# Earlier state loads, histories between channels, later head transposes and a result buffer in a hybrid decoder layer

## The diff under test

Four things are done. The load of the sample states of heads 0 and 1 becomes a unit of its own (`s0in`) behind the last `uh` unit. The four `hists` units of block 0 move from behind the delta steps into the dense list, one behind each channel group of the Conformer convolution. In blocks 1 to 3 the transposes of the last tile's heads (`otail`) are taken out of the steps and come after the fourth dense unit behind the last step. And `fin` writes y into two buffers of their own (`xa`, which lie in the memory of the feed-forward part's `uniC`), so the load of x waits for y to be computed and no longer for its store; a result with t of 2 or more waits for the store of t - 2.

```diff
--- before.py
+++ after.py
@@ -110,7 +110,10 @@
 
 def beside_first(b):
 
-    out = [("z", b, c) for c in range(4)] + [("confhist", b)] + [("glu", b, k) for k in range(4)] + [("uh", b, c) for c in range(11)] + [("cconv", b, k, g) for k in range(4) for g in range(4)] + [("ln", b, piece, 0) for piece in range(5)]
+    out = [("z", b, c) for c in range(4)] + [("confhist", b)] + [("glu", b, k) for k in range(4)] + [("uh", b, c) for c in range(11)] + [("s0in", b)]
+    for k in range(4):
+        out += [("cconv", b, k, g) for g in range(4)] + [("hists", b, 0, 0) if k == 0 else ("hists", b, 1, k - 1)]
+    out += [("ln", b, piece, 0) for piece in range(5)]
     return [(mix_cols(u), [u]) for u in out] + [(40, us) for us in norm_units(b + 1)]
 
 
@@ -219,20 +222,25 @@
         if b == LASTP:
             steps += [[("histp", b, kind, g)] for kind in range(2) for g in range((1, 3)[kind])]
         if b == 0:
-            steps += [[("hists", b, kind, g)] for kind in range(2) for g in range((1, 3)[kind])]
             dense = beside_first(b)
         else:
             dense = ffn_units(b - 1, norm_units(b + 1) if b < LASTB else [])
+        if b:
+            steps.remove([("otail", b, nt - 1)])
         total = sum(cols for cols, us in dense)
         put, done = 0, 0
         for n, us in enumerate(steps):
             for u in us:
                 yield u
+            behind = 0
             while put < len(dense) and (done < total * (n + 1) / (len(steps) * (1.38 if b else 1.0)) or n == len(steps) - 1):
                 for u in dense[put][1]:
                     yield u
                 done += dense[put][0]
                 put += 1
+                behind += n == len(steps) - 1
+                if b and behind == 4:
+                    yield ("otail", b, nt - 1)
         if b == 0:
             for t in range(1, nt):
                 yield ("xin", 0, t)
@@ -510,6 +518,10 @@
 
     def xrow(t):
         return xt[:, t, :] if t < 4 else x5
+
+    def yrow(t):
+
+        return xa[t % 2]
 
     def ptile(t):
         return ptile4[:, t, :] if t < 4 else ptx
@@ -1127,6 +1139,9 @@
             elif kind == "cconv":
                 k, g = u[2], u[3]
                 if g == 3:
+                    if k == 0 and b >= 2:
+                        for t in range(sum(BLOCKS[b - 2])):
+                            act.wait_ge(*done("y_out%d" % t, b - 2))
                     for r, (c0, c1) in enumerate(rngs(b)):
                         n = min(c1, L) - c0
                         if ns:
@@ -1613,7 +1628,15 @@
                 dve.wait_ge(*done("frst", b, t))
                 dve.wait_ge(*done("gfin", 0))
                 dve.wait_ge(*done("xple", b, t, 1))
-                dve.scalar_tensor_tensor(out=xrow(t), in0=xrow(t), scalar=sm[:, 3:4], in1=gfin_bc[:], op0=ALU.mult, op1=ALU.mult).then_inc(*sig("y", b, t))
+                if t >= 2:
+                    dve.wait_ge(*done("y_out%d" % (t - 2), b))
+                else:
+                    for tt in range(sum(BLOCKS[b + 2]) if b + 2 <= LASTB else 0):
+                        dve.wait_ge(*done("hb", b + 2, tt, "mix"))
+                    for q in range(4 if b < LASTB else 0):
+                        dve.wait_ge(*done("usave", b, 10, q))
+                    dve.wait_ge(*filled("fconv", b, 10, 3, last_range(b)))
+                dve.scalar_tensor_tensor(out=yrow(t), in0=xrow(t), scalar=sm[:, 3:4], in1=gfin_bc[:], op0=ALU.mult, op1=ALU.mult).then_inc(*sig("y", b, t))
             elif kind in ("histp", "hists"):
                 what, g = u[2], u[3]
                 ncol = (32, 4, 4)[what] if kind == "histp" else (128, 48, 32)[what]
@@ -1885,12 +1908,12 @@
                     sp.wait_ge(*filled("oi", 0, npt))
                     sp.wait_ge(*filled("s", 0, npt, 3, 3))
                 elif t < sum(BLOCKS[b - 1]):
-                    sp.wait_ge(*done("y_out%d" % t, b - 1))
+                    sp.wait_ge(*done("y", b - 1, t))
                 else:
                     sp.wait_ge(*filled("qkv", b, 15, last_range(b)))
                 rows = (first_tile(b) + t) * 128
                 sp.dma_start(out=xrow(t), in_=x_s if t >= npt else x_p[rows:rows + 128, :]).then_inc(*landed("x_in%d" % t, b))
-            elif kind == "eg":
+            elif kind == "s0in":
                 sp.wait_ge(*filled("uh", 10))
                 for h in range(2):
                     sp.dma_start(out=S0f[h], in_=st_S[:, h, :, :].rearrange("s k v -> k s v")).then_inc(*landed("S0f_in%d" % h, h))
@@ -1909,7 +1932,7 @@
                 t = u[2]
                 dst = y_s if t >= npt else y_p[(first_tile(b) + t) * 128:(first_tile(b) + t + 1) * 128, :]
                 sp.wait_ge(*done("y", b, t))
-                sp.dma_start(out=dst, in_=xrow(t)).then_inc(*landed("y_out%d" % t, b))
+                sp.dma_start(out=dst, in_=yrow(t)).then_inc(*landed("y_out%d" % t, b))
             elif kind == "histp":
                 what, g = u[2], u[3]
                 sp.wait_ge(*drained(kind, what, g))
```

## The program it belongs to

```python
def _layer(x, p, conf_buf, dn_buf, S, ffn_buf, ...):
    h = _rmsnorm(x, norm_mix_g)
    u = h @ w_in
    c_val, c_gate, qkv, z, b_in, a_in = _split_cols(u)
    conf_out, conf_buf_new = _conformer_conv(c_val, c_gate, conf_buf, ...)   # GLU, causal conv of 31, LayerNorm, swish
    qkv_c, dn_buf_new = _causal_dwconv(qkv, dn_buf, dn_conv_w)               # causal conv of 4
    ...
    o, S_new = _gated_delta_chunked(q, k, v, g, beta, S)                     # 4 heads of 128 x 128 state
    o = _rmsnorm(o, dn_norm_g) * jax.nn.silu(z)
    x = x + jnp.concatenate([conf_out, o], axis=-1) @ w_out
    up, ffn_buf_new = _causal_dwconv(_rmsnorm(x, norm_ffn_g) @ w_up, ffn_buf, ffn_conv_w, ffn_conv_b)
    gate, val = jnp.split(up, 2, axis=-1)
    x = x + (jax.nn.silu(gate) * val) @ w_down
    x = x + (p @ w_ple) * jax.nn.sigmoid(x @ w_ple_gate)
    return x, conf_buf_new, dn_buf_new, S_new, ffn_buf_new

y = _rmsnorm(x, norm_final_g)   # prompts: 8 x 2048 x 1024 from zero states; samples: 128 x 8 x 1024 from given states
```

## The kernel as it stood

| what | value |
|---|---|
| median of 3 runs | 1726.06 us (1722.79 to 1726.48) |
| the profiled execution's own time | 1722.61 us |
| its span, slowest core (core 7) | 1721.4 us |
| spans of the 8 cores | 1700.4 to 1721.4 us |
| granted TensorE clock, mean of core 7 | 0.923 |
| TensorE (PE) busy | 1435.0 us, 83% |
| VectorE (DVE) busy | 779.4 us, 45% |
| ScalarE (ACT) busy | 598.8 us, 35% |
| GpSimd (POOL) busy | 594.3 us, 35% |
| chain that ended last | PE 65%, DVE 8%, issue 8%, DMA 8%, ACT 6%, POOL 3% |

### Profiler output for the unedited kernel

The page is one execution under the profiler, slowest core; times in us unless marked ns, Lnnn a source line. Parts: engine busy times, 40 slices in busy tenths (PEclk is TensorE's granted clock), DMA queues, the critical chain, the costliest instruction groups (busy, mean ns, idle before and its releaser), DMA issues.

```text
span 1721.4 us, 31229 instructions; the slowest of 8 cores (1700.4 to 1721.4 us)
## 1 busy us (share of the span) xinstructions
PE 1435.0 (83%) x9525; PEld 804.2 (47%) x9525; DVE 779.4 (45%) x1383; ACT 598.8 (35%) x1104; POOL 594.3 (35%) x1041
## 2 busy tenths in 40 slices
PE   3877735698999878898999877997899978799996
PEld 2546534344555443344555433554455533355442
DVE  3254445432566634413566354313565615443315
ACT  2542321245444313245444231336344403222204
POOL 2415422184654211474544101651344301333200
PEclk9998957899999989898999998998899989899998
DMA  8330046631543475523544657312344347644362
GB/s 171 65 74 2 8 107 181 130 67 30 94 94 74 98 143 136 111 50 59 96 74 75 150 107 166 68 28 47 56 75 75 75 86 155 143 80 94 68 107 72
DMA packets 39722, 154.51 MB, mean 90 GB/s; under 512 B 4147, under 2 KB 16152, under 8 KB 26719
## 3 DMA queue, kind: packets, MB, share of 16 engines
q0 software_dynamic: 18288, 112.81, 37.2%
q1 hardware_dynamic: 21279, 39.72, 7.2%
HBM read 250.54 MB, written 15.49 MB: 155 GB/s over the span
## 4 chain that ended last, share of the span: by engine, by line
PE 65%; DVE 8%; issue 8%; DMA 8%; ACT 6%; POOL 3%; SPq 1%; DVEq 1%; ACTq 0%; POOLq 0%
PE pb L956 17%; PE pb L989 8%; PE pb L652 7%; PE pb L732 6%; PE pb L970 6%; PE pb L1015 2%; PE pb L664 2%; DMA xt<-x_p 2%; PE pb L637 2%; PE pb L641 2%; PE pb L827 2%; PE pb L846 1%; DMA xt<-x_s 1%; PE pb L832 1%; PE pb L619 1%
## 5 line engine op out<-in xcount | busy, mean ns | idle before, releaser
L956 PE MATMUL pb<-hTf,wr 128*128 128x512 bf16 x1408 | 343.7, 390 | 4.0 <-DVE rowf L1580 2.3
L956 PEld LDWEIGHTS pb<-hTf,wr 128*128 128x128 bf16 x1408 | 135.2, 100 | 145.6 <-issue 20.5
L989 PE MATMUL pb<-wr,uniA 128*128 128x512 bf16 x704 | 165.1, 394 | 18.2 <-DVE xt L1598 9.9
L1819 POOL TENSOR_TENSOR dgf<-ident_b,fwT 128x384 bf16<-128x384 bf16 x176 | 142.0, 830 | 0.0
L732 PE MATMUL pb<-cbp,dgc 128*128 128x512 bf16 (+2 forms) x620 | 126.2, 340 | 15.0 <-POOL dgc L1741 14.0
L1628 POOL TENSOR_TENSOR small<-small,mhalf 128x1 f32<-128x1 f32 x51 | 28.3, 555 | 297.2 <-DVE small L1312 202.1
L1741 POOL TENSOR_TENSOR dgc<-ident_b,cwT 128x1024 bf16<-128x1024 bf16 x64 | 118.2, 1854 | 34.5 <-PE pb L734 20.0
L652 PE MATMUL pb<-hTa,wr 128*128 128x512 bf16 x512 | 125.3, 389 | 0.0
L989 PEld LDWEIGHTS pb<-wr,uniA 128*128 128x128 bf16 x704 | 70.1, 101 | 104.1 <-issue 31.2
L1246 ACT ACTIVATE sig<-pb,colsT 128x512 f32<-128x512 f32 x110 | 68.3, 622 | 92.1 <-PE pb L970 73.7
L1195 ACT ACTIVATE PTm<-pb 128x512 bf16<-128x512 f32 x102 | 60.8, 596 | 99.2 <-PE pb L827 99.1
(11 more groups left out here) (357 smaller groups left out, 2631.3 us busy)
## 6 DMA issues: line engine op xcount, KB each, us to landing
wr<-w_up POOLq DMA_DIRECT2D x44, 1024.0 KB, 8.4
wr<-w_in POOLq DMA_DIRECT2D x24, 1024.0 KB, 9.4
wr<-w_down POOLq DMA_DIRECT2D x16, 1024.0 KB, 8.4
xt<-x_p SPq DMA_DIRECT2D x17, 512.0 KB, 8.0
wr<-w_out POOLq DMA_DIRECT2D x8, 1024.0 KB, 8.5
wr<-w_pg POOLq DMA_DIRECT2D x8, 1024.0 KB, 8.2
y_p<-xt SPq DMA_DIRECT2D x15, 512.0 KB, 3.0
uniC<-x_p SPq DMA_DIRECT2D x13, 512.0 KB, 6.2
```

The lines of the kernel that those rows point to most:

```text
L956: ins = pe.matmul(o[:, 0:c1 - c0], lhsT=wbuf(("wu", b, i))[:, kc, q * 128:(q + 1) * 128], rhs=htf(c0, c1)[:, kc, :], start=kc == 0, stop=k ...
L989: ins = pe.matmul(bank("down", b, h, t), lhsT=act_rows(t * 128, t * 128 + 128)[:, k0 + kk, :], rhs=wbuf(("wd", b, h, g))[:, kk, :], start= ...
L1819: ins = pool.tensor_tensor(out=dgf[ui][:, q, :, :], in0=ident_b[:].unsqueeze(1).to_broadcast([128, 3, 128]), in1=fw3[:, :, chunks[q]].unsq ...
```

## Expected

The prediction took the chain of waits on transfers as what the change shortens: 18 + 3 - 3 + 16 + 3 = 37 us, so 1689 us, range 1668 to 1706.

## On the chip

New time over old: 0.9952, so close to no change.

The changed kernel takes 1717.01 us (median) against 1724.88 us for the kernel before: the ratio is 0.9952, 95% interval [0.9934, 0.9971], some 8 us faster. The forecast was 1689 us, 37 us faster.

The account below looks back on a forecast made before the run.

Parts of the forecast that it names:

- the result buffer at the joints: Joints of the blocks: with rows of their own, x's load and y's store start together, saving 8, 6 and 2 us.
- transposes, copies and waits: Block 0: the transposes, copies and waits put between the convolution's channels cost perhaps 3 us.
- The end of block 0: Histories spread between the convolution's channels let the transposes begin near 307, the sums waiting for the output projection: some 18 us saved.
- The 3 us for the early loads: Block 0: of the 9.79 us state load only 3 us count as gain, as block 1's norms stand ahead.
- The later head transposes: TensorE no longer stands behind the last norm in two or three blocks: perhaps 3 us gained.
- The strongest way to slower: Joints: with two result rows VectorE stalls for stores; with histories stalling block 0's chain, about 1735 us; slower overall 0.07.

## Review

### Why the prediction was wrong

The prediction had the direction right and the size wrong, 37 us forecast against some 8 measured. The main cause of the 8 us: two parts of the change each bring 9 to 10 us, and a side effect that the diff does not show takes 10 us back. Taking the histories out of block 0's tail makes the first GLU matmul of block 1 start 8.9 us earlier, even with the state loads late (10.0 with both; means of the eight cores); putting the head transposes back alone costs 10 us (ratio to the kernel before 1.001 instead of 0.9952); and putting the turn of the PSUM banks, which the program gives out in a ring, back by two, with nothing else touched, gains 10 us (0.9892). The other two parts, the result buffer and the early state loads, are worth nothing measurable in this kernel.

- **The step that failed most: the result buffer at the joints, forecast 8 + 6 + 2 = 16 us.** At a joint x is loaded where y has just been computed; the prediction took most of the wait for y's store as gain once y has rows of its own. With the rows put back into x alone, the kernel takes 0.994 of the time before [0.9918, 0.9962], not slower than with the buffer, and the three joints take 92.9 us together instead of 93.1 (mean of the eight cores; 93.5 before the change). The prediction saw that the DMA engines were fully busy (237 GB/s) and that the same bytes remain, and still took most of the store's 12.92 and 11.65 us as gain. With full engines, the load that took 8.23 us behind the store takes 19.26 us beside it. Leaving the stores of blocks 0 to 2 out takes the whole kernel to 0.9835: it is the bytes that cost, not the order. The Trainium skill's page "DMA: Bandwidth & Descriptors", section "Issuing engines are not separate DMA queues", says that transfers started by different engines end up on the same 16 DMA engines and interleave; the trace agrees: over the 19 us of that load the weights that GpSimd started took 66.8% of the 16 engines and SyncE's transfers 29.1%.
- **The step that was missing: 10 us lost to PSUM banks.** The prediction priced the moved histories by the time of their transposes, copies and waits (3 us) and not by the turns that they take in the ring of eight banks. In block 2 a matmul of the delta rule (its decay matrix) now waits 2.72 us for the bank of a LayerNorm sum; behind that idle stretch come lower clock and a late chain: over the next two windows of core 7 the granted clock means 0.84 and 0.76, where it stood at 1.00 before, and eight matmuls take 2.87 instead of 1.89 us. From the LayerNorm sums to the first up projection, 26.1 us became 33.3, and 26.1 again with the ring put back.
- **The end of block 0, forecast 18 + 3 - 3 = 18 us net, brought 10.0** (first GLU matmul of block 1, mean of the eight cores: 320.9 to 310.9). The mechanism was right: histories gone from the chain, output projection in their place, 15.23 us for its 64 matmuls (14 forecast). But it began at 296.27 and not at 292, because the 3 us counted as the cost of the moved histories were too few: with the histories behind the delta steps and the early loads kept, the last norm of the samples ends at 285.3 us, in the changed kernel at 292.7, which is 7.4 us later (before: 287.5). The 3 us for the early loads came to 0 with them: with the loads put back late, the first state cast comes at the same distance from the Conformer part. One norm of block 1 more stands ahead of the states now, and GpSimd's memsets of two tiles that the state matmuls read slid from 212 to 234 us, beside that norm on VectorE, which took 4.75 us instead of 0.75 right ahead of the state casts. How much of the 7.4 us is due to that norm was not tried.
- **The later head transposes, forecast 3 us, brought 10.** The waits of TensorE for the last norm were 5.6 us in block 1's delta steps and 4.9 us in block 2's, and the idle time was followed by a stretch at a mean granted clock of 0.67 that the prediction did not count. The 10 us are what is left of some 14 in blocks 1 and 2 after a loss of nearly 5 in block 3, which the prediction did not see either.
- **The strongest way to slower, VectorE stalling for one of two result rows, did not come about**: at the first joint the writes of the rows waited 3.6 us for GpSimd and 1.9 us for nothing that the profile names, and over the whole kernel none of the 17 waited for a store (core 7). Without the two rows the time is the same.
- Added up: 10 for block 0 (of it 0 for the loads), 10 for the transposes, 0 for the buffer, minus 10 for the banks, gives some 10 us; the mean of the cores' spans in the two profiled executions fell by 10.5, and the ratio says 8. Against the forecast that is 16 less for the buffer, 10 less for the banks, 8 less for block 0 and 7 more for the transposes.

### What to carry to other kernels

Where PSUM banks are given out in turn, moving any unit that takes a bank moves the bank of everything behind it: list the banks of both programs, look for a new pair of neighbours on one bank, and put the turn back before judging the move. Before a wait for a transfer is taken as gain, read the DMA share in its window: near 1, as at 0.96 here, the second buffer only traded a store and a short load for one long load (12.92 and 8.23 us for 19.26), while fewer bytes brought about 20 us. An idle stretch of an in-order TensorE can cost more than its length: here a wait of 5.6 us was followed by 7 us at a mean granted clock of 0.67, and behind one of 2.72 us eight matmuls took 2.87 us instead of 1.89.

### What was not expected of the hardware

A TENSOR_SCALAR of VectorE (128x1024, f32 to bf16) that began 0.42 us ahead of a GpSimd memset took 4.75 us instead of 0.75. It ended 0.55 us behind the second of two memsets of 1.93 us. This is no chance: in the changed kernel and the five runs that keep its moved histories, the norm beside the memsets took 4.75 us on each of the eight cores; in the kernel before and with the histories put back, where the memsets end by 217 us, no norm of this kind took over 1.2 us on any core. The Trainium skill's page "SBUF — State Buffer", section "Who interferes with whom", says that `tensor_scalar` can use a port pair that it shares with GpSimd, and that the loser of that pair blocks fully for the other's instruction. The trace agrees with the full block; that it lasts over two memsets in a row is what this trace adds. The norm began ahead of both memsets, but 0.22 us behind the start of a DMA issue on GpSimd (0.64 us), and no run shows whether that issue has a part in it. Whether moving the memsets back alone would return the 4 us was not tried.
